# A two-layer streaming encoder on one core: the layer loop written out on four engines

## Chip, cores and metric

The kernel runs on one core of one Trainium2 chip. The metric is the device time of one execution in microseconds (us). Before the change the median of three runs is 2727.99 us, with runs from 2727.15 to 2732.45 us.

## What is computed

The reference is one inference step of a two-layer encoder over 512 prompt tokens and 64 sample tokens with 256 cached ones, model width 1024. Each layer normalises its input, projects it with one wide matrix, runs three token mixers beside each other (latent attention with 8 heads, retention with 4 heads, band attention with 8 heads and a learned bias), gates and merges them, then does a cross-attention into 256 memory tokens with 4 heads and a squared-ReLU MLP of width 4096. Cut to its frame:

```python
def trunk_layer(x, pos, l, P, mem_k, mem_v, past):
    u = rms_norm(x, P['g_pre_mix'][l])
    z = jnp.einsum('bsd,de->bse', u, P['w_in'][l])
    ...                                       # o_a latent, o_b retention, o_c band
    merged = gates[:, :, 0] * br_a + gates[:, :, 1] * br_b + gates[:, :, 2] * br_c
    x = x + rms_norm(jnp.einsum('bsd,de->bse', merged, P['w_out'][l]), P['g_post_mix'][l])
    u = rms_norm(x, P['g_pre_mem'][l])
    x = x + rms_norm(memory_attend(u, mem_k, mem_v, P['w_mem_q'][l], P['w_mem_o'][l]), P['g_post_mem'][l])
    u = rms_norm(x, P['g_pre_ff'][l])
    h = jnp.square(jax.nn.relu(jnp.einsum('bsd,df->bsf', u, P['w_up'][l])))
    x = x + rms_norm(jnp.einsum('bsf,fd->bsd', h, P['w_down'][l]), P['g_post_ff'][l])
```

The outputs are the new x of all tokens and, for each layer, the caches and states that the mixers leave.

## The kernel before, in words

All 576 tokens stay in the core's memory through both layers, features on the partitions. A weight is brought in as units of 128x1024 numbers: ScalarE issues the load (`load`, L694 to L697) and rounds the unit to a high part (`hi`, L699 to L701), GpSimd subtracts to get the low part (L682), and TensorE multiplies high by high, high by low and low by high. One such product of 128 output rows is a job: 8 steps of 3 weight tiles and 2 token halves, 48 matmuls on L371, in one of two PSUM slots. VectorE takes each job out of PSUM (`job`, L1010 to L1014), ScalarE does exponentials, squares, roots and sigmoids, SyncE issues the other loads and the stores.

Each engine has its own written-out program of one layer, and the order of the work is written by hand, with semaphores that count up through the whole run. Around it stands a loop on registers over the two layers, on TensorE (L299), ScalarE (L734), VectorE (L1006) and SyncE (L1554). The count that a wait looks for then depends on the register `l`, as in these lines:

```python
            with pe.Fori(0, DEPTH) as l:                                      # L299
                def slot():
                    pe.wait_ge(job_free, l * JOBS + at["job"] + n["job"] + 1)  # L305
                def unit():
                    pe.wait_ge(lo_done, l * UNITS + at["unit"] + n["unit"] + 3)  # L323
```

So the engine's sequencer first computes the count into a register (the profile shows these as ALU_OP or FUSED_REGOPS on the line of the wait) and then runs the instruction that waits. [...] A load or store whose place in HBM depends on `l` has register steps too (FUSED_REGOPS and MOVE on its line, as on L696, L1612 and L1614).

Inside a layer, the MLP runs in four chunks of 16 jobs. The first and the last are written out; the two in the middle are one body in an inner loop on TensorE (L659), ScalarE (L963) and VectorE (L1527). GpSimd has its own loop over all units (L685).

A layer ends with `update_x` (L1085 to L1104): VectorE adds the normed result to x in eight pieces, ScalarE rounds and squares each piece, TensorE sums the squares with ones (`stat`, L328 to L332; matmuls on L292), ScalarE takes the root (L715), VectorE inverts it (L1070). The next layer begins with a job on the new x (L523), whose output VectorE scales (`scale_job`, L1044) with that inverse.

Other lines that the prediction names: `invert` (L1067 to L1071) is a reciprocal and a drain; `maxima` (L1106 to L1126) waits for a loaded bias at the first tile of a band head (L1116) and then adds it (L1120); `load_mem` (L1611 to L1615) are SyncE's loads ahead of those of the memory tokens (L1625), which ScalarE squares (`square`, L758 to L762).

Of the kernel before, what the change touches and what calls it, by code (L numbers as in the profile page):

```python
# [14 lines left out]
DEPTH = 2  # L15
# [139 lines left out]
def build(nc, x_in, mem_in, w_in, ckv_in, kpe_in, state_in, bandk_in, bandv_in, memk_in, memv_in,  # L155
          bias_in, gain_in, gain_x_in, const_in, rope_in, mask_in, y_out, ckv_out, kpe_out, retp_out, rets_out,
          bandk_out, bandv_out, memk_out, memv_out):
    with ExitStack() as ctx:
# [117 lines left out]
        def counts(*names):  # L276
            return {k: AHEAD.get(k, 0) for k in names}
# [5 lines left out]
        def _(pe):  # L283
# [5 lines left out]
            def add_squares(k, kt, pieces=HALVES):  # L289

                for po, nn, so in pieces:
                    mm = pe.matmul(scores_ps[:, po:po + nn], ONES, SQ[:, k % 2, so:so + nn],  # L292
                                   start=(k == 0), stop=(k == kt - 1))
                mm.then_inc(sq_used, 1)

            for k in range(KT):
                pe.wait_ge(sq_ready, k + 1)
                add_squares(k, KT)
            with pe.Fori(0, DEPTH) as l:  # L299
                n = counts("job", "unit", "sq", "ready", "item")  # L300
                at = dict(job=0, unit=0)

# [100 lines left out]
                def turn(it, i, head):  # L403


                    pe.wait_ge(probs, l * ITEMS + it + 1)
                    pe.wait_ge(turned, l * ITEMS + it + 1)
                    for j, (c, _) in enumerate(head["tiles"][i][2]):
                        mm = pe.transpose(turn_ps[:, j * P:(j + 1) * P], PROB[:, it % 3, c:c + P], IDENT)  # L409
                    mm.then_inc(turn_done, 1)  # L410

                def weigh(it, i, head):

                    kts = head["tiles"][i][2]
                    pe.wait_ge(turned, l * ITEMS + it + 2)

                    pe.wait_ge(out_free, l * ITEMS + it + 1)
                    for j, (_, t) in enumerate(kts):
                        mm = pe.matmul(out_ps[:, 0:P], V[:, head["vs"], t, :], probT[:, j * P:(j + 1) * P],  # L419
                                       start=(j == 0), stop=(j == len(kts) - 1))  # L420
                    mm.then_inc(out_done, 1)
# [271 lines left out]
        def _(act):  # L693
# [15 lines left out]
            def root_of_sum(dst, features, w=NT):  # L709

                if w == NT:
                    dst, src = halves(dst), halves(scores_ps[:, :])[:, :, 0:HALF]
                else:
                    src = scores_ps[:, 0:w]
                act.activation(dst, src, ACT.Sqrt, bias=cst("eps"), scale=1.0 / features).then_inc(act_done, 1)  # L715
# [15 lines left out]
            act.wait_ge(c_loaded, 16)  # L731
            act.wait_ge(sq_used, KT + 2)
            root_of_sum(rstd[:, :], D)
            with act.Fori(0, DEPTH) as l:  # L734
                n = counts("job", "unit", "gate", "sq", "ask", "item")
                at = dict(job=0, unit=0)

# [246 lines left out]
        def _(dve):  # L984
# [18 lines left out]
            dve.wait_ge(act_done, 1)  # L1003
            v.reciprocal(rstd[:, :], rstd[:, :])
            dve.drain()
            with dve.Fori(0, DEPTH) as l:  # L1006
                n = counts("job", "gate", "ready", "ask", "done", "item", "store", "rounded")
                at = dict(job=0)

# [536 lines left out]
        def _(sp):  # L1546
# [4 lines left out]
                if i == 0:  # L1551
                    sp.dma_start(const[:, :], const_in).then_inc(c_loaded, 16)

            with sp.Fori(0, DEPTH) as l:  # L1554
                n = dict(store=0)

                def store(dst, src):
# [276 lines left out]
```

## Time and profile before

| what | us |
|---|---|
| median of three runs (lowest, highest) | 2727.99 (2727.15, 2732.45) |
| the profiled execution | 2735.7 |
| its span, from the first to the last instruction | 2733.9 |
| TensorE matmul busy | 2539.8 |
| TensorE weight load busy | 2408.9 |
| VectorE busy | 1462.7 |
| ScalarE busy | 798.6 |
| GpSimd busy | 829.5 |

The profile is of one execution, so durations are added up against its 2735.7 us. PE is TensorE's matmuls, PEld its weight loads, DVE is VectorE, ACT is ScalarE, POOL is GpSimd, SP is SyncE. A letter q behind an engine's name means its sequencer, which waits, computes on registers, branches and issues DMAs; this is not counted as busy. L305 is line 305 of the kernel. In the chain of waits "issue" is time in which the engine waited for nothing that the profile shows. The mean granted TensorE clock is 0.968 of the higher of its two levels.

### The profile page before, as it was taken

The page shows a single profiled execution, that of the slowest core. Times are in us where ns is not written, and L with a number is a line of the kernel's source. Part 1 is how long each engine was busy: PE and PEld are TensorE (multiplying, and loading weights), DVE is VectorE, ACT ScalarE, POOL GpSimd, SP SyncE. Part 2 cuts the span into 40 slices and gives each one's busy share as a digit, 9 for nine tenths or more (in the row PEclk, how much of TensorE's full clock was granted, in tenths as well). Part 3 has the DMA queues.
Part 4 walks back from the last instruction along what each step waited for, and adds up shares of the span by engine and source line. Part 5 has one row for each costly group of instructions (what it writes and reads, how often), then busy time and mean ns, then how long its engine had stood idle before and what let it go on. Part 6 is the DMA issues. An engine that isn't in the chain of part 4 may idle for free.

```text
span 2733.9 us, 46597 instructions
## 1 busy us (share of the span) xinstructions
PE 2539.8 (93%) x17836; PEld 2408.9 (88%) x17836; DVE 1462.7 (54%) x2248; ACT 798.6 (29%) x1432; POOL 829.5 (30%) x335
## 2 busy tenths in 40 slices
PE   8799999999989899999788999999999898999996
PEld 7689889889978799999687898898899787999995
DVE  5761564464564835335757516635646557254266
ACT  4442122344334311111324421223432433111112
POOL 3114223222423234334321232142134232343342
PEclk9999999999999999999889999999999999999998
DMA  4113113222212122222121121132232221222222
GB/s 143 42 33 103 47 49 95 67 88 90 79 65 90 54 78 86 85 77 85 62 78 42 58 85 47 42 101 76 76 93 78 65 91 53 80 86 85 77 86 81
DMA packets 65687, 204.73 MB, mean 75 GB/s; under 512 B 7936, under 2 KB 16000, under 8 KB 65360
## 3 DMA queue, kind: packets, MB, share of 16 engines
q10 hardware_dynamic: 47808, 174.08, 20.3%
q1 hardware_dynamic: 17680, 27.90, 3.1%
q8 instruction: 136, 2.23, 0.3%
q14 instruction: 63, 0.52, 0.1%
HBM read 190.93 MB, written 11.03 MB: 74 GB/s over the span
## 4 chain that ended last, share of the span: by engine, by line
PE 81%; DVE 9%; DVEq 5%; issue 2%; ACT 1%; DMA 1%; SPq 0%; ACTq 0%
PE job L371 68%; PE outp L419 4%; PE scores L399 3%; DVE rstd L1070 2%; DVEq L1097 2%; PE turn L409 1%; PE scores L292 1%; DVE arena L1061 1%; PE job L380 1%; DVEq L1133 1%; DVE rstd L1078 1%; DVEq L1243 1%; DVE x L1098 1%; DVEq L1076 1%; PE job L581 0%
## 5 line engine op out<-in xcount | busy, mean ns | idle before, releaser
L371 PE MATMUL job<-arena,w_hi 128*128 128x288 f32 (+1 forms) x9984 | 1818.4, 304 | 22.4 <-DVE q L1320 4.9
L371 PEld LDWEIGHTS job<-arena,w_hi 128*128 128x128 f32 x9984 | 1495.5, 191 | 69.4 <-issue 25.5
L682 POOL TENSOR_TENSOR w_lo<-raw,w_hi 128x1024 fp32r<-128x1024 f32 x331 | 829.3, 2505 | 1873.0 <-ACT w_hi L701 1873.0
L371 PE MATMUL job<-arena,w_lo 128*128 128x288 f32 (+1 forms) x4992 | 1086.8, 297 | 0.0
L371 PEld LDWEIGHTS job<-arena,w_lo 128*128 128x128 f32 x4992 | 816.7, 191 | 0.0
L701 ACT ACTIVATE w_hi<-raw 128x1024 fp32r<-128x1024 f32 x331 | 349.8, 1057 | 1123.3 <-PE job L371 924.9
L1044 DVE TENSOR_TENSOR tmp<-job,rstd 128x576 f32<-128x576 f32 x64 | 48.5, 757 | 233.1 <-PE job L371 232.5
L292 PE MATMUL scores<-q,const 128*128 128x288 f32 (+1 forms) x296 | 102.0, 482 | 72.3 <-ACT q L762 62.6
L419 PEld LDWEIGHTS outp<-probT,v 128*128 128x128 f32 x992 | 129.7, 191 | 42.7 <-ACT probT L794 29.1
L419 PE MATMUL outp<-probT,v 128*128 128x128 f32 x992 | 149.0, 281 | 18.4 <-DVE arena L1141 16.4
L1033 DVE CAST arena<-tmp 128x576 fp32r<-128x576 f32 x64 | 150.7, 2355 | 5.7 <-issue 1.2
L292 PEld LDWEIGHTS scores<-q,const 128*128 128x128 f32 x296 | 61.4, 224 | 95.9 <-ACT q L762 72.6
L1521 DVE TENSOR_TENSOR m<-job,m 128x576 f32<-128x576 f32 x48 | 36.4, 758 | 199.1 <-PE job L371 199.1
L399 PE MATMUL scores<-k,q 128*128 128x256 f32 (+9 forms) x320 | 112.9, 438 | 27.3 <-DVE q L1244 16.3
L800 ACT ACTIVATE arena<-outp 64x128 fp32r<-64x128 f32 (+3 forms) x200 | 52.5, 263 | 218.4 <-PE outp L419 215.5
L794 ACT ACTIVATE probT<-turn 128x256 f32<-128x256 f32 (+3 forms) x200 | 87.2, 436 | 90.5 <-PE turn L409 89.0
L1510 DVE SCALAR_TENSOR_TENSOR tmp<-job,rstd 128x576 f32<-128x576 f32 x64 | 48.5, 758 | 113.8 <-PE job L371 113.5
L1070 DVE RECIPROCAL rstd<-rstd 128x576 f32<-128x576 f32 x24 | 90.0, 3749 | 28.8 <-ACT rstd L715 25.0
L1039 DVE COPY m<-job 128x576 f32<-128x576 f32 x48 | 36.3, 756 | 127.6 <-PE job L371 127.6
L1134 DVE TENSOR_SCALAR prob<-prob,small 128x256 f32<-128x256 f32 (+4 forms) x200 | 91.9, 460 | 15.6
L1141 DVE TENSOR_TENSOR arena<-outp,arena 64x128 fp32r<-64x128 f32 (+3 forms) x200 | 55.0, 275 | 84.3 <-ACT arena L800 82.2
L409 PE MATMUL turn<-const,prob 128*128 128x128 f32 x496 | 88.4, 276 | 0.0
(157 smaller groups left out, 1707.5 us busy)
## 6 DMA issues: line engine op xcount, KB each, us to landing
raw<-in_w ACTq DMA_DIRECT2D x332, 512.0 KB, 3.5
bias<-in_bias SPq DMA_DIRECT2D x16, 256.0 KB, 2.8
x<-in_x SPq DMA_DIRECT2D x4, 576.0 KB, 9.3
cs<-in_rope SPq DMA_DIRECT2D x4, 576.0 KB, 4.2
out_o_bandk<-k SPq DMA_DIRECT2D x8, 288.0 KB, 3.2
out_o_bandv<-tmp SPq DMA_DIRECT2D x8, 288.0 KB, 3.3
out_y<-x SPq DMA_DIRECT2D x1, 2304.0 KB, 6.9
bias<-in_mem SPq DMA_DIRECT2D x8, 256.0 KB, 4.9
```

Source lines behind the costliest of these rows:

```text
L292: mm = pe.matmul(scores_ps[:, po:po + nn], ONES, SQ[:, k % 2, so:so + nn], start=(k == 0), stop=(k == kt - 1))
L371: mm = pe.matmul(ps[0:m, po:po + nn], w[:, s, c:c + m], x[:, k, so:so + nn], start=(k == 0 and w is WHI and x is hl[0]), stop=(k == kt - 1 ...
L399: pe.matmul(score_ps[s][:, 0:w], head["q"][0:rows, t0:t0 + P], K[0:rows, head["k"], c:c + w], start=True, stop=True).then_inc(score_done, 1)
L409: mm = pe.transpose(turn_ps[:, j * P:(j + 1) * P], PROB[:, it % 3, c:c + P], IDENT)
L419: mm = pe.matmul(out_ps[:, 0:P], V[:, head["vs"], t, :], probT[:, j * P:(j + 1) * P], start=(j == 0), stop=(j == len(kts) - 1))
L682: nc.gpsimd.tensor_tensor(WLO[:, u % RING, :], RAWS[:, u % RAW, :], WHI[:, u % RING, :].bitcast(F32), ALU.subtract).then_inc(lo_done, 1)
L701: act.activation(WHI[:, u % RING, :], RAWS[:, u % RAW, :], ACT.Copy).then_inc(hi_done, 1)
L794: act.activation(probT[:, 0:w], turn_ps[:, 0:w], ACT.Copy).then_inc(turned, 1)
L1033: v.tensor_copy(hi, src)
L1070: v.reciprocal(ap, ap)
L1134: v.tensor_scalar(PROB[:, it % 3, 0:w], PROB[:, it % 3, 0:w], small[:, s * 4 + 3:s * 4 + 4], None, ALU.mult).then_inc(probs, 1)
L1141: v.tensor_tensor(O_HL[1][o0:o1, ot, t0:t1], out_ps[o0:o1, c0:P], O_HL[0][o0:o1, ot, t0:t1].bitcast(F32), ALU.subtract).then_inc(out_free, 1)
```

## The change

The loop over the two layers is written out on TensorE, ScalarE, VectorE and SyncE: `l` is a number while the program is built, and each of these engines has two copies of the layer's instructions behind each other. Counts and places in HBM that depend on `l` alone become constants. The inner loop over the two middle MLP chunks stays a loop, once in each copy. GpSimd's program is as it was.

```diff
-            with pe.Fori(0, DEPTH) as l:
+            for l in range(DEPTH):
                 n = counts("job", "unit", "sq", "ready", "item")
...
-            with act.Fori(0, DEPTH) as l:
+            for l in range(DEPTH):
                 n = counts("job", "unit", "gate", "sq", "ask", "item")
...
-            with dve.Fori(0, DEPTH) as l:
+            for l in range(DEPTH):
                 n = counts("job", "gate", "ready", "ask", "done", "item", "store", "rounded")
...
-            with sp.Fori(0, DEPTH) as l:
+            for l in range(DEPTH):
                 n = dict(store=0)
```

## Rows read from the trace of the kernel before

**Rows 1.** The page: busy time of the engines, and the chain that ended last.
```profile
PE 2539.8 (93%) x17836; PEld 2408.9 (88%) x17836; DVE 1462.7 (54%) x2248; ACT 798.6 (29%) x1432; POOL 829.5 (30%) x335
...
PE 81%; DVE 9%; DVEq 5%; issue 2%; ACT 1%; DMA 1%; SPq 0%; ACTq 0%
```

**Rows 2.** Chain of waits from 1360 us, around the layers' border: start us, us, what.
```profile
1365.66 1.88 PE scores L292 x4
1367.53 2.72 issue
1370.25 24.89 PE job L371 x168
```

**Rows 3.** Single lines, L299 and L659: TensorE's branches; times are ns min/median/max, first and last start us.
```profile
L299 PEldq COMPARE_BRANCH  x2: 67/2057/4047, 1365.8 to 2720.3; - x2
...
L659 PEldq COMPARE_BRANCH  x4: 76/153/247, 1130.4 to 2587.3; - x4
```

**Rows 4.** Timelines of VectorE and ScalarE from 1367 us: start us, us, instruction [idle before].
```profile
1368.34 3.75 DVE L1070 RECIPROCAL rstd<-rstd 128x576 f32<-128x576 f32 x1 [2.46 <-ACT rstd L715]
1379.59 0.76 DVE L1044 TENSOR_TENSOR tmp<-job,rstd 128x576 f32<-128x576 f32 x1 [7.49 <-PE job L371]
...
1370.39 1.06 ACT L701 ACTIVATE w_hi<-raw 128x1024 fp32r<-128x1024 f32 x1 [2.08 <-issue]
1370.62 0.35 ACTq L696 DMA_DIRECT2D raw<-in_w  x1
1379.67 1.06 ACT L701 ACTIVATE w_hi<-raw 128x1024 fp32r<-128x1024 f32 x1 [8.21 <-PE job L371]
```

**Rows 5.** Windows: us, busy of PE, PEld, DVE, ACT, POOL, PEclk, DMA share, GB/s.
```profile
20.87:43.26 22.39, 22.39 (x169) 22.39 (x169) 12.03 (x10) 9.93 (x11) 14.01 (x6) 1.00 0.38 120
...
1370.25:1376.40 6.15, 6.15 (x26) 6.15 (x27) 1.85 (x1) 1.06 (x1) 2.37 (x1) 0.50 0.63 193
1376.40:1395.15 18.75, 18.75 (x145) 18.75 (x145) 8.33 (x9) 5.78 (x7) 6.98 (x3) 1.00 0.33 98
```

**Rows 6.** Single lines: register steps ahead of some waits on TensorE, VectorE and ScalarE.
```profile
L305 PEldq ALU_OP  x382: 32/32/32, 24.8 to 2683.3; - x191
...
L1013 DVEq ALU_OP  x474: 40/40/52, 30.6 to 2687.5; - x158
...
L744 ACTq ALU_OP  x322: 35/35/41, 30.7 to 2699.1; - x161
...
L1116 DVEq FUSED_REGOPS  x8: 46/46/64, 507.0 to 1968.5; - x8
L1116 DVEq EVENT_SEMAPHORE  x8: 21/21/21, 519.7 to 1978.8; - x8
```

**Rows 7.** Chain of waits in the MLP, TensorE's long piece across the first inner branch.
```profile
1124.97 20.13 PE job L371 x151
```

**Rows 8.** Chain of waits: the first and the last register step between a drain and VectorE's next work.
```profile
70.22 0.07 issue
70.29 0.04 DVEq L1013
70.33 0.04 issue
70.37 0.46 DVE q L1238
...
2290.25 0.04 issue
2290.29 0.04 DVEq L1013
2290.33 0.05 issue
```

**Rows 9.** Chain of waits from 507 us: a band head's first tile.
```profile
507.02 0.06 DVEq L1116
507.08 0.05 issue
507.13 0.29 DVE prob L1120
507.43 0.03 DVEq L1122
507.46 0.05 issue
507.51 0.30 DVE small L1124
```

**Rows 10.** Chain of waits from 644 us, SyncE's loads of the cross-attention.
```profile
645.58 0.03 SPq L1614
645.61 0.03 issue
```

**Rows 11.** DMA queues: TensorE's instructions come as packets of queue q8.
```profile
q8 instruction: 136, 2.23, 0.3%
```

## Prediction, made before the result was known

> **What bounds the kernel now.** I read the page first. TensorE's matmuls are busy for 93% of the span and the chain that ended last is 81% TensorE [rows 1], so an edit that shortens waits is worth only what it takes off this chain. "Issue", time in which nothing visible was waited for, is 2% of it, and VectorE's sequencer 5%. The change removes three kinds of thing: the branches back to the layer's start, register steps ahead of waits, register steps ahead of DMAs. So I looked for each on the chain: the border between the layers, then each kind of register step.
>
> At the border the chain shows one large piece. TensorE ends the last sum of squares at 1367.53, then 2.72 us pass as issue, then the first job of layer 2 starts [rows 2]. The single lines say why: the branch of L299 took 4047 ns the one time it was taken and 67 ns at the end, where it falls through. The inner loop's branch on L659 took at most 247 ns [rows 3], and TensorE ran on across it: a piece of 20.13 us from 1124.97 covers the branch at 1130.4 [rows 7].
>
> Elsewhere a register step takes 32 to 40 ns and there are hundreds [rows 6]: 382 of L305 alone would be 12 us, 474 of L1013 19 us. They cost this only where the engine stands idle meanwhile. In that long piece in the MLP TensorE never pauses, so its sequencer is ahead there. They show on the chain behind a drain, where the sequencer starts with nothing queued [rows 8].
>
> **The border.** Written out, the code runs on with no branch. TensorE could start at 1367.53: the last piece of x was ready before the last sum, the weights were loaded, and a PSUM slot was free. It gains 2.72 us [rows 2]. What else waits there? VectorE inverts until 1372.09 and then stands idle for 7.49 us until the first job is done at 1379.59 [rows 4]; starting TensorE 2.7 us earlier still leaves it almost 5 us. VectorE's own branch lies in that idle time and is worth nothing; the cover stays. ScalarE loses 2.08 us at its branch, with the next rounding at 1370.39, but then it waits 8.21 us for a job [rows 4]; nothing. SyncE's branch comes long before the layer's end; nothing.
>
> The clock decides how much of 2.72 us arrives. [...] The same 168 matmuls took 24.89 us [rows 2], against 22.39 us at 1.00 in layer 1 [rows 5], so this low stretch costs 2.5 us. If its end stays at 1376.40 while TensorE starts earlier, the time won is worked at half speed, and the gain is 1.36 us. If the low stretch ends as long after the start as now, it is 2.72. If without the stall there is no low stretch behind the border, 2.72 + 2.50 = 5.2. I take 2.7, the middle one, because the clock rose only 6.15 us after the work began, as if counted from it.
>
> [...]
>
> **Register steps on the chain.** Behind a drain, with a register step: 0.07 + 0.04 + 0.04 us to the next work [rows 8]. Without one: 0.05, as behind the drain of L1122 [rows 9]. That is 0.10 us each. I count 9 in each layer on the chain, 18 in all, the first at 70.29 and the last at 2290.29 [rows 8]: 1.8 us. At L1116 a wait remains, since two waits precede L1120; a step of 46 ns, on the chain [rows 9], becomes a plain wait as the one of 21 ns on the same line [rows 6], 0.025 us less on each of 8, 0.2 us. SyncE's loads for the cross-attention carry a MOVE of 0.03 and a gap of 0.03 to 0.04 us [rows 10], three a layer on the chain: 6 x 0.07 = 0.4 us. Together 2.4 us. Bounds: nothing, if TensorE or a neighbour becomes last at once wherever VectorE gets 0.1 us earlier; and about twice that, 4.8 us, if steps just off the chain count as well.
>
> ScalarE's register steps and address MOVEs per weight unit [rows 6] lie under the rounding of 1.06 us [rows 4] and in waits for jobs; nothing now, and the cover stays, as that rounding is unchanged. TensorE's own steps: nothing, by the unbroken MLP piece [rows 7].
>
> **What is added.** No wait is added and nothing is moved past a queue. The program is longer, but its instructions were fetched for layer 2 anyhow: 136 packets of queue q8, at 0.3% of the DMA engines [rows 11]. I cost that at nothing.
>
> **The sum.** 2.7 + 2.4 = 5.1 us. The profiled execution of 2735.7 us would become 2730.6; it stands 7.7 us above the median of 2727.99, and the same 5.1 us off the median give 2722.9. That is 0.19%; 0.2% of this kernel is 5.5 us, about what a measurement can tell from no change.
>
> **Rivals.**
>
> The clock comes back too. The low stretch behind the border goes with the stall: a further 2.5 us, 2720.4. For it: layer 1 had the same matmuls at 1.00 throughout [rows 5]. Against it: the work before the border, sums of 1.88 us among waits [rows 2], stays as it is. 0.22.
>
> Little arrives. The border gains at half clock only, 1.4 us, and of the register steps a quarter, 0.6 us: 2726.0. For it: VectorE's steps are 0.1 us each, small against other chains beside them. [...] 0.25. [...]
>
> [...] 0.08. [...]
>
> **How the numbers follow.** My forecast, 2722.9, gets 0.45. The range reaches from 2718 (border 5.2 and register steps 4.8, by the bounds) to 2728.5, which holds the case in which little arrives and a bad draw of the clock; it leaves out the slower case and the far tails. Faster by over 0.2%, below 2722.5: nearly all of the clock's case and somewhat under half of the forecast's, 0.40. Slower by over 0.2%, above 2733.4: the missing branch with low clock stretches elsewhere, 0.05. Within: 0.55.
>
> **What would show it.** Right: no issue piece over 0.2 us between the last sum of layer 1 and the first job of layer 2; no rows for L299's branch; L1013's register steps gone but for the inner loop; gaps of 0.05 us behind VectorE's drains; q8 with a few packets fewer. The forecast is wrong if TensorE waits at the border for VectorE, ScalarE or a load instead, if L659's branch shows 4 us, or if the granted clock in the first 25 us of layer 2 is 1.00 or stays low much longer.

## The result, and the profile after

The changed kernel takes 2710.98 us, median of five runs (2695.56 to 2712.35), against 2727.99 before: ratio 0.9929, interval 0.9909 to 0.9949. That is 17 us where 5.1 were forecast, below the range. The profiled execution is the lowest of the five (span 2693.8 us); the others have spans of 2708.6 to 2710.5, so some 15 us of this trace are a draw, and a repeat stands beside it below.

First the page of the changed kernel: busy time, chain, instruction queue.

```profile
PE 2509.1 (93%) x17836; PEld 2381.3 (88%) x17836; DVE 1468.8 (55%) x2248; ACT 797.1 (30%) x1432; POOL 830.9 (31%) x335
...
q8 instruction: 130, 2.13, 0.3%
...
PE 81%; DVE 12%; DVEq 3%; issue 1%; ACT 1%; DMA 1%; SPq 0%; ACTq 0%
```

Against [rows 1], issue on the chain is 1% and not 2, VectorE's sequencer 3% and not 5. But TensorE, with the same 17,836 matmuls, is busy for 30.7 us less. Work that was not changed became faster; some 10 us of it are a draw of this execution, the faster of two rates in one layer's feed-forward stage (last section). The chain of waits at the border:

```profile
1342.53 2.29 PE scores L292 x4
1344.82 22.86 PE job L371 x168
```

The issue piece of 2.72 us is gone, and the same 168 matmuls take 22.86 us and not 24.89 [rows 2]. The windows of this stretch say why: 0.50 at the start of layer 2 became 0.91 and 1.00 (columns as in [rows 5]).

```profile
1344.82:1350.00 5.18, 5.18 (x37) 5.18 (x37) 3.75 (x1) 1.69 (x2) 2.40 (x1) 0.91 0.35 104
1350.00:1367.67 17.67, 17.67 (x134) 17.67 (x133) 9.63 (x9) 5.66 (x7) 7.13 (x3) 1.00 0.49 146
```

The single lines: L299 has no row any more, the inner loop's branch stayed short, and of 474 register steps on VectorE's wait for a job 60 are left, those of the inner loop. On TensorE's L305 most register steps became waits in an instruction of their own (EVENT_SEMAPHORE, 90 on this line before).

```profile
L659 PEldq COMPARE_BRANCH  x4: 76/145/240, 1112.5 to 2546.7; - x4
...
L1013 DVEq ALU_OP  x60: 40/40/52, 1025.6 to 2542.8; - x60
...
L305 PEldq EVENT_SEMAPHORE  x336: 51/51/51, 24.4 to 2642.6; - x168
L305 PEldq ALU_OP  x60: 32/32/42, 1012.9 to 2540.3; - x60
```

So the steps stand where a count or a place depends on a register: the 382 ALU_OP of L305 [rows 6] became 60, and on ScalarE's loads (L696) 328 FUSED_REGOPS and 328 MOVE became 64 of each, the first at 1015.3, in the inner loop.

The rest of the gain is spread out. Windows of the kernel before over the retention stage (300 to 450), the branch behind it and band attention (450 to 770), and the latter again in layer 2 (1770 to 2110):

```profile
300.00:450.00 150.00, 141.02 (x913) 128.70 (x912) 90.73 (x142) 33.58 (x35) 37.62 (x15) 0.93 0.20 62
450.00:770.00 320.00, 307.85 (x2231) 295.69 (x2229) 163.04 (x308) 111.20 (x237) 94.14 (x38) 0.99 0.26 81
...
1770.00:2110.00 340.00, 327.93 (x2369) 315.39 (x2369) 170.62 (x321) 119.05 (x246) 101.49 (x40) 0.98 0.27 84
```

and of a repeat of the changed kernel (e9 below):

```profile
300.00:450.00 150.00, 142.29 (x966) 131.10 (x967) 91.88 (x142) 35.24 (x36) 40.01 (x16) 0.98 0.21 66
450.00:770.00 320.00, 305.40 (x2231) 292.53 (x2229) 165.46 (x309) 112.67 (x239) 96.76 (x39) 1.00 0.26 83
...
1770.00:2110.00 340.00, 320.44 (x2341) 307.78 (x2341) 176.14 (x323) 117.20 (x245) 102.57 (x41) 0.99 0.26 82
```

In the 150 us of the retention stage alone the mean granted clock rose from 0.93 to 0.98, and 53 more matmuls got done. But this stage varies from trace to trace of one program. e4 below turned out to be the changed program once more, and its trace has 0.93 there:

```profile
300.00:450.00 150.00, 142.28 (x923) 129.84 (x923) 90.77 (x141) 33.56 (x34) 38.40 (x15) 0.93 0.20 62
```

So what a kernel loses to the clock is read from means over many runs.

**How the runs are read from here.** Each run has its span and mean granted clock. Span x (1 - clock) is what it lost to the clock; time less that loss is the rest, work and stalls. Over 77 runs of the kernel before, in four batches, the mean time is 2726.5 us with a loss of 83.0; over 36 of the changed program, 2706.5 with 67.5 (standard errors of 1.1 us or less). So of 20.0 us, 15.5 are the clock and 4.5 the rest. Idle time in a stretch at half clock counts half in each, so the stalls are read more directly from a trace: the gaps between TensorE's matmuls, from the end of one to the start of the next, add up to 172.6 us before, and to 163.1 to 165.0 us in the five traces of the changed program. That is 7.6 to 9.5 us of stalls, where the forecast had 5.1; and the clock was left out of the forecast, but for the border.

### The profile page after: what moved, and what is told of

Read it like the earlier page. It is cut to its first block, busy times and chain, and to the rows that moved or that the text cites. A ratio compares the mean times of both kernels' runs of the same rounds, so it can differ in the third digit from the quotient of the medians.

```text
span 2693.8 us, 43443 instructions
## 1 busy us (share of the span) xinstructions
PE 2509.1 (93%) x17836; PEld 2381.3 (88%) x17836; DVE 1468.8 (55%) x2248; ACT 797.1 (30%) x1432; POOL 830.9 (31%) x335
## 4 chain that ended last, share of the span: by engine, by line
PE 81%; DVE 12%; DVEq 3%; issue 1%; ACT 1%; DMA 1%; SPq 0%; ACTq 0%
PE job L371 68%; PE outp L419 4%; PE scores L399 3%; DVE rstd L1070 2%; PE turn L409 1%; PE scores L292 1%; DVE x L1098 1%; DVE arena L1061 1%; DVEq L1097 1%; PE job L380 1%; DVE rstd L1078 1%; DVE arena L1141 1%; PE job L581 0%; DVE q L1081 0%; DVEq L1133 0%
## 5 line engine op out<-in xcount | busy, mean ns | idle before, releaser
L371 PE MATMUL job<-arena,w_hi 128*128 128x288 f32 (+1 forms) x9984 | 1799.6, 302 | 18.9 <-DVE q L1320 5.3
L371 PEld LDWEIGHTS job<-arena,w_hi 128*128 128x128 f32 x9984 | 1479.8, 190 | 63.6 <-issue 29.6
L371 PE MATMUL job<-arena,w_lo 128*128 128x288 f32 (+1 forms) x4992 | 1080.5, 295 | 0.0
L371 PEld LDWEIGHTS job<-arena,w_lo 128*128 128x128 f32 x4992 | 810.9, 189 | 0.0
L1044 DVE TENSOR_TENSOR tmp<-job,rstd 128x576 f32<-128x576 f32 x64 | 48.5, 758 | 225.2 <-PE job L371 224.9
L419 PEld LDWEIGHTS outp<-probT,v 128*128 128x128 f32 x992 | 129.2, 191 | 43.4 <-ACT probT L794 29.0
L419 PE MATMUL outp<-probT,v 128*128 128x128 f32 x992 | 148.4, 280 | 18.9 <-DVE arena L1141 16.9
L292 PE MATMUL scores<-q,const 128*128 128x288 f32 (+1 forms) x296 | 100.1, 475 | 70.4 <-ACT q L762 61.4
L292 PEld LDWEIGHTS scores<-q,const 128*128 128x128 f32 x296 | 61.2, 223 | 93.5 <-issue 52.8
L399 PE MATMUL scores<-k,q 128*128 128x256 f32 (+9 forms) x320 | 110.1, 428 | 26.5 <-DVE q L1244 15.2
L1141 DVE TENSOR_TENSOR arena<-outp,arena 64x128 fp32r<-64x128 f32 (+3 forms) x200 | 55.0, 275 | 82.3 <-ACT arena L800 80.0
```

Source lines behind the costliest of these rows:

```text
L371: mm = pe.matmul(ps[0:m, po:po + nn], w[:, s, c:c + m], x[:, k, so:so + nn], start=(k == 0 and w is WHI and x is hl[0]), stop=(k == kt - 1 ...
L399: pe.matmul(score_ps[s][:, 0:w], head["q"][0:rows, t0:t0 + P], K[0:rows, head["k"], c:c + w], start=True, stop=True).then_inc(score_done, 1)
L1141: v.tensor_tensor(O_HL[1][o0:o1, ot, t0:t1], out_ps[o0:o1, c0:P], O_HL[0][o0:o1, ot, t0:t1].bitcast(F32), ALU.subtract).then_inc(out_free, 1)
```

## The experiments

| kernel | ratio to before, 95% | mean us | lost to the clock | rest | gaps, one trace |
|---|---|---|---|---|---|
| before (77 runs) | 1 | 2726.5 | 83.0 | 2643.5 | 172.6 |
| changed (36 runs, with e1, e4, e9, e13) | 0.990 to 0.994 by batch | 2706.5 | 67.5 | 2638.9 | 163.1 to 165.0 |
| e2 TensorE alone written out | 0.9989 [0.9967, 1.0011] | 2722.5 | 81.6 | 2640.9 | 168.2 |
| e3 TensorE alone in its loop | 0.9972 [0.9956, 0.9989] | 2717.5 | 73.8 | 2643.8 | 168.7 |
| e5 two copies, all on registers | 0.9967 [0.9952, 0.9982] | 2717.8 | 76.9 | 2640.9 | 168.7 |
| e6 registers on VectorE | 0.9959 [0.9943, 0.9975] | 2714.1 | 72.1 | 2642.0 | 167.0 |
| e7 registers on ScalarE, SyncE | 0.9950 [0.9934, 0.9965] | 2713.5 | 68.3 | 2645.1 | 168.2 |
| e8 registers on TensorE | 0.9941 [0.9922, 0.9960] | 2710.5 | 70.0 | 2640.5 | 164.5 |
| e10 one met wait more | 0.9943 [0.9922, 0.9964] | 2711.7 | 73.6 | 2638.1 | 166.4 |
| e11, e15 three met waits more | 0.9954, 0.9949 | 2716.4 | 75.0 | 2641.4 | 164.3, 167.3 |
| e12 inner loops out too | 0.9921 [0.9904, 0.9938] | 2707.0 | 67.6 | 2639.3 | 163.8 |
| e14 TensorE's waits turned about | 0.9912 [0.9886, 0.9939] | 2705.7 | 70.8 | 2634.9 | 162.9 |
| e16 a met wait ahead of VectorE's | 0.9988 [0.9975, 1.0001] | 2723.8 | 79.2 | 2644.6 | 171.0 |

The standard error of a loss is 0.9 to 3.0 us in the rows with 5 to 12 runs. The gaps beside the sums of squares (L292) vary by up to 2 us among the traces of the changed program (66.1 to 67.9 us), so smaller differences between sums of gaps say little.

**Two copies as loops of one trip (e1 on four engines, e4 on TensorE).**

```diff
-            with pe.Fori(0, DEPTH) as l:
+            for l0 in range(DEPTH):
+              with pe.Fori(l0, l0 + 1) as l:
```

> The layer body stands twice in the program of all four engines, as in the changed kernel, but each copy is a loop of one trip, so that waits and sizes still come from registers: the far branch at the border goes, the register steps stay. Theory A (the register steps hold back TensorE often enough that its granted clock drops in the retention and band stages, and without them it does not): only the border is gained, 3 to 5 us, so about 2723 to 2725 us, and the stretches at a granted clock of 0.50 before 1300 us stay as in the kernel before (about 175 us of them in all). Theory B (all that counts is the border): about 2711 us, as the changed kernel. Theory C (which stretches fall to 0.50 hangs on the placement of the work in time, and any small shift moves them): some time between 2695 and 2730 us, with the sum of the stretches at 0.50 apart from both 175 and 125 us, by 0.5 us of time for each us of them.

> As the changed kernel, but TensorE's two copies are loops of one trip, so that TensorE alone still waits on registers. Theory A: TensorE's register steps are only some 10 of the 32 on the chain, so 2711 to 2716 us. Theory B: about 2711 us. Theory C: no order; between 2695 and 2730 us, in step with the sum of stretches at 0.50.

Measured: 0.9930 (0.9910 to 0.9951) and 0.9939 (0.9913 to 0.9965). It looks like theory B, but the layer's number had become a constant again. In e1 VectorE's wait for a job has 60 register steps, not 474:

```profile
L1016 DVEq ALU_OP  x60: 40/40/52, 1030.4 to 2560.3; - x60
```

So both runs are the changed program once more and told nothing between the theories. They serve as repeats. As such they bear on theory C: five measurements of one program lie between 0.9898 and 0.9939, so a kernel has a mean of its own, but which stretches are low differs from trace to trace (the retention stage above).

**One side at a time (e2, e3).** The line of the change on TensorE alone, or on the other three alone.

> Only TensorE's loop over the layers is written out; ScalarE, VectorE and SyncE keep theirs. Theory A: TensorE's own register steps and the border's branch on it go, those of the helpers stay; between the two kernels, about 2715 to 2722 us. Theory B: the branch that held TensorE at the border is TensorE's own, so about 2711 us unless VectorE's or ScalarE's branch takes its place (then about 2726). Theory C: no order; anywhere between 2695 and 2730 us, in step with the sum of stretches at 0.50.

> The complement: ScalarE, VectorE and SyncE are written out, TensorE keeps its loop. Theory A: the border's 2.7 us stay, the helpers' register steps go; about 2718 to 2724 us. Theory B: about 2728 us, as the kernel before. Theory C: no order, and the gains of this run and of the one with TensorE alone do not add up to the 17 us of the whole change.

At the border both did as forecast. With TensorE written out, the chain of e2 has no issue piece:

```profile
1366.14 1.94 PE scores L292 x4
1368.07 7.05 PE job L371 x53
```

With TensorE in its loop, e3 keeps it, 2.01 us behind a branch of 3747 ns (chain, then the single line):

```profile
1363.42 2.01 issue
1365.43 9.64 PE job L371 x51
```

```profile
L299 PEldq COMPARE_BRANCH  x2: 67/1907/3747, 1361.2 to 2702.9; - x2
```

So the stall at the border is TensorE's own branch, and no helper's branch takes its place. But e3, which keeps it, gained more than e2, which removes it: mean loss to the clock 73.8 against 81.6. Theory B, the border alone, falls. In time e2 (2722.5) and e3 (2717.5) just miss theory A's ranges. Together they gain 13.0 of the 20.0 us, with an error of some 2.5, so the two sides do not add up, as theory C had said; why is open.

**Two copies with true registers (e5).**

```diff
-            with pe.Fori(0, DEPTH) as l:
+            for l0 in range(DEPTH):
+                reg = pe.alloc_register(f"layer_{l0}")
+                pe.reg_mov(reg, l0)
+                l = pe.snap(reg, min_val=0, max_val=DEPTH - 1)
```

The same on the other three engines. This takes the far branch away and nothing else.

> Both copies of the layer stand in the program, so there is no far branch, and in each copy the layer's number is read from a register, so that every engine works out its waits and addresses as in the kernel before (the loop of one trip had been folded to constants and told nothing of this). Theory A (the register steps lengthen TensorE's stalls, and its clock falls more often for it): the border alone is gained, 3 to 5 us, ratio 0.998 to 0.999 (2722 to 2724 us), sum of TensorE's idle time about 169 us, mean granted clock of the runs about 0.970. Theory B (what counts is that the program runs straight on): ratio 0.993 as the changed kernel, idle about 164 us, clock about 0.975. Theory D (the steps cost what the forecast gave them and the clock moves by itself): 2.4 us above the changed kernel, ratio 0.994.

```profile
L1022 DVEq ALU_OP  x474: 40/40/52, 29.8 to 2667.4; - x158
```

The steps are all there. The mean is 2717.8 us, which splits the 20 us of the means: without the far branches 8.7 less than before (6.1 clock, 2.6 rest), without the register steps another 11.3 (9.4 clock, 2.0 rest), with errors of 1.5 to 2 us. The chip of e5 had no run of the changed program, but by ratio to before e5 (0.9952 to 0.9982) and e1 (0.9910 to 0.9951) lie apart. Theory A had 2722 to 2724, theories B and D 2711 and 2713; none is met. Where the far branches' 8.7 us lie isn't shown: e2, without TensorE's branch and its register steps, gained 4.0. In the retention stage e5's trace has about the clock of the kernel before, but so has e4's, so this window says nothing for theory A; the mean loss, 76.9 us against 67.5, does:

```profile
300.00:450.00 150.00, 141.14 (x907) 128.86 (x908) 89.92 (x141) 33.50 (x34) 37.01 (x15) 0.92 0.20 61
```

**Registers on one engine (e6, e7, e8).** The changed kernel with e5's lines on one engine, or on ScalarE and SyncE.

> The changed kernel, with VectorE alone on registers again. Theory A: VectorE is the helper that TensorE waits for most, so most of the 14 us go that the helpers' registers cost beside a written-out TensorE; ratio 0.996 to 0.998, clock 0.971 to 0.973. Theories B and D: 0.993 to 0.994.

> The changed kernel, with ScalarE and SyncE on registers again. Theory A: what VectorE's registers do not cost of the helpers' 14 us, ratio 0.994 to 0.996. Theories B and D: 0.993 to 0.994.

> The changed kernel, with TensorE alone on registers again, no far branch. On TensorE a release reaches the work after 113 ns through a register step and after 104 ns through a wait instruction of its own, so theory A gives it next to nothing: ratio 0.993 to 0.995, and of what TensorE's loop costs (9 us between the changed kernel and the one where TensorE alone keeps its loop) the branch is nearly all. If instead its registers are what costs, ratio 0.996 to 0.997.

VectorE costs 7.6 us in the mean, ScalarE with SyncE 7.0, TensorE 4.0; together 18.6, more than the 11.3 of all at once, with errors of 1 to 2 us each. No engine alone carries it, and none of the three shows in the clock beyond its scatter (losses of 68.3 to 72.1, the latter with an error of 2.7). In ratio e7 and e8 lie in theory A's ranges and e6 just below its own; e6 and e7 lie above the 0.993 to 0.994 of theories B and D.

**The inner loops too (e12).** The three inner loops as Python loops; their register offsets go.

> The changed kernel with the inner loops of the feed-forward stage written out too, so that no register is left on the four engines. There TensorE runs without stalls and the inner branches took 0.08 to 0.24 us each, so every theory gives 0 to 1 us: ratio 0.992 to 0.994. If the two rates of TensorE in that stage (130.0 and 133.3 ns a matmul at the same clock) hang on the loop, the faster one would hold in all runs: ratio 0.986 to 0.989.

0.9921, no different from the changed kernel: the steps that TensorE never waits for cost nothing that shows (0.5 us in the means, with an error of 2).

**More waits that are met (e10, e11, e15).** Behind each of VectorE's waits for a job or a root stand one or three waits on c_loaded, which was met at the start.

```diff
                     dve.wait_ge(job_done, l * JOBS + at["job"] + n["job"] + 1)
+                    more()
```

> The changed kernel with one more wait instruction on VectorE behind each of its waits for a TensorE job and for ScalarE's root, on a semaphore that was met at the start: no register is read, but VectorE's work starts some 0.07 us later after each release (93 against 23 ns). Theory A in its general form (what costs is that TensorE's stalls are longer, by whatever means, and its clock pays on top): 2 to 4 us more idle time than the changed kernel and clock 0.971 to 0.973, ratio 0.995 to 0.997. Theory E (the registers cost in some way of their own, not by longer stalls): ratio and clock as the changed kernel, 0.993 and 0.974.

> The same with three more waits, 0.2 to 0.25 us a release. Theory A: 6 to 10 us more idle time, clock 0.968 to 0.971, ratio 0.998 to 1.002, about the whole gain of the change lost again and more lost to the clock than to the idle time. If the clock does not follow the stalls, only the idle time is added: ratio 0.995 to 0.997 with clock 0.974.

> The kernel with three met waits behind each of VectorE's, once more. In the first run they ran ahead of the release and lengthened hardly a stall (0.2 us over 99 stalls), yet the time was 11 us above the changed kernel, nearly all of it lost to the clock. Theory A: that was chance, and it is within 4 us of the changed kernel of this batch. Theory F: it is again 8 to 14 us above, with a loss to the clock of 75 us or more.

The dose arrived in part. By the semaphore events of the trace the late wait stayed the instruction's own, and where VectorE waits for a release it still starts 23 ns after it. But behind a drain the added waits do delay it: from the drain of L1303 to the start of L1044 (lines of the changed kernel) it takes 0.11 us in e10 and 0.21 in e11 and e15, against 0.04 in e13. e10 lies at 2711.7 us, and e11 and e15 agree: 2716.4 us in the mean, 75.0 lost to the clock, against 67.5. Theory F's 75 us of loss and 8 us of time were just missed by e15 (73.3 and 7.5 over e13), theory A's 4 us clearly. Some stalls did grow: in e15 the one before L389's first matmul behind L566 is 1.28 us on average against 1.21 in e13, the one between L380 and L371 1.37 against 1.32. Without the gaps beside L292 the sums are 98.1 us in e11 and 99.3 in e15, against 96.2 to 97.7 in the changed program, more than the 0.2 us that the expectation has over 99 stalls. Whether this is enough for 7 us of clock is open.

**The late wait in an instruction of its own (e16, with e13 as its base).** Here the dose arrives, and no register is read: in the trace 290 of VectorE's releases went through a wait instruction, with 92 ns from release to work, where e13 has 11 of them.

```diff
+                    dve.wait_ge(c_loaded, 16)
                     dve.wait_ge(job_done, l * JOBS + at["job"] + n["job"] + 1)
```

The same ahead of the wait for act_done.

> The changed kernel a third time, as the base of this batch: ratio 0.990 to 0.995, loss to the clock (span times one minus the granted clock, mean of the runs) 65 to 72 us.

> The changed kernel with a met wait ahead of each wait of VectorE for a job or a root, so that the late one goes to an instruction of its own: 93 against 23 ns from release to work on VectorE, as a register step cost there (112), without any register. Theory A: 2 to 4 us more idle time than the changed kernel and 3 to 8 us more lost to the clock; ratio 0.995 to 0.998. Theory F: the idle time alone, ratio 0.994 to 0.995.

Ratio 0.9988 against 0.9928 of e13 on the same chip: nearly the whole gain is lost again, 15.6 us in the mean, of which 14.8 are clock (79.2 against 64.4). e10 has as many added waits, in the other order, and lies 12.1 us lower (error 3.4; on another chip, 0.9943 against 0.9988 by ratio), so it is the late release that costs, more than the added instruction. Behind a drain the wait costs the 0.07 us expected. The chain of e16 there, in layer 2, and that of the changed kernel:

```profile
1414.84 0.08 issue
1414.92 0.02 DVEq L1014
1414.94 0.04 issue
1414.98 0.46 DVE q L1240
```

```profile
1394.63 0.07 issue
1394.70 0.46 DVE q L1238
```

That is 0.14 us against 0.07; before, with a register step, it was 0.15 [rows 8]. At the same place of layer 1 it is 0.56 us in e16; single pieces longer by some 0.35 us stand at other places in other traces too, and what makes them is open. The gaps between TensorE's matmuls add up to 171.0 us against 163.1 in e13, 7.9 more; what lies in a low stretch of them counts half in the rest.

So later releases on VectorE lower TensorE's clock with no register in play, and the time lost, 15.6 us, is about twice what the gaps grew by. Theory F, the stall time alone, falls.

**Shorter stalls (e14).** TensorE's `weigh` waits for out_free first and turned second, and a job's slot is taken ahead of its weight unit.

```diff
-                    pe.wait_ge(turned, l * ITEMS + it + 2)
                     pe.wait_ge(out_free, l * ITEMS + it + 1)
+                    pe.wait_ge(turned, l * ITEMS + it + 2)
```

> The changed kernel with the order of two waits turned about on TensorE: out_free ahead of turned in weigh, and the wait for a free job ahead of the one for a unit of weights. Of two waits the one written first becomes the instruction's own, and in the changed kernel the late one stood second: 136 ns from release to matmul against 44 in about 44 stalls of the full-clock stretches. Theory A (the time, and the clock with it, follow the length of the stalls): 44 x 0.09 = 4 us less idle time and some of the clock with it, 4 to 9 us below the changed kernel, ratio 0.990 to 0.992 where the changed kernel has 0.9935. Theory F (the clock follows something else that the change did, not the length of the stalls): 4 us at most, loss to the clock as in the changed kernel.

The stalls aimed at did get shorter: the 52 gaps between L399 and L419 (lines of e13) add up to 12.21 us against 13.63 in e13. Timelines at the first heads, e13 and then e14: VectorE's L1141 (L1143) ends at 106.96 and TensorE starts at 107.11; in e14 it ends at 106.30 and TensorE starts at 106.36.

```profile
106.67 0.29 DVE L1141 TENSOR_TENSOR arena<-outp,arena 64x128 fp32r<-64x128 f32 x1
...
107.11 0.46 PE L419 MATMUL outp<-probT,v 128*128 128x128 f32 x2 [0.45 <-DVE arena L1141]
```

```profile
106.01 0.29 DVE L1143 TENSOR_TENSOR arena<-outp,arena 64x128 fp32r<-64x128 f32 x1
...
106.36 0.38 PE L421 MATMUL outp<-probT,v 128*128 128x128 f32 x1 [0.36 <-DVE arena L1143]
```

But the dose is small, where 4 us were expected: all gaps add up to 162.9 us against 163.1, and without those beside L292 to 94.7 against 97.0. 0.9912 (0.9886 to 0.9939) can't be told from e13's 0.9928 (0.9913 to 0.9943), and the loss to the clock did not fall (70.8 against 64.4, with errors of 3.0 and 2.0). So e14 decides nothing between theories A and F, and the link between stalls and clock is shown in one direction only. A possible reason, not tried: in latent and band attention, where these stalls lie, the changed kernel is hardly at the low clock any more (1.00 from 450 to 770 above), so little was left to win there.

**The base of the batch with e10 to e12 (e9).**

> The changed kernel once more, as the base of this batch: ratio 0.991 to 0.995, TensorE idle 164 us, mean granted clock 0.973 to 0.975.

0.9898 (0.9868 to 0.9929), the best of the five measurements of the changed program, which otherwise have 0.9928 to 0.9939.

## Why the prediction was wrong

- **The border, stall.** Right. The 2.72 us went, by TensorE's own branch (e2, e3), nothing took its place, and the helpers' branches were hidden. The gaps from L292 to L371 add up to 7.5 us before and to 4.7 to 5.0 in the changed program's traces.
- **The border, clock.** I chose the middle value, with the low stretch (0.50 from 1370.25 to 1376.40 [rows 5]) kept at its length. The rival was right: 24.89 became 22.86 us, a further 2.0.
- **Register steps, stall.** The unit was near: VectorE now starts 0.07 us behind a drain and not 0.15, so 0.08 us each and not 0.10. The sum was too small. The gaps between TensorE's matmuls are 168.7 us in e5 and 163.1 to 165.0 in the changed program, 4 to 6 us for the steps where 2.4 were forecast (in the rest 2.0 went, with an error of 2). And a term put at nothing was not nothing: ScalarE's steps, with SyncE's, cost 7.0 us in e7 over all runs of the changed program and 5.3 over e13. TensorE's own, put at nothing too, stand at 4.0 us in e8, with an error of 2.3. ScalarE's work starts 104 ns after its release through a register step and 23 without; in e5's trace 112 of its releases went through one (FUSED_REGOPS), in the changed kernel's 36. The 0.2 us at L1116 assume that one of its two waits stays in an instruction of its own. No run shows that term in time; the changed kernel's trace has 16 EVENT_SEMAPHORE of 21 ns on that line, where before it had 8 of them and 8 register steps of 46 ns.
- **The step that failed** is the sum of register steps, "0.10 us each ... 1.8 us", bounded by "about twice that, 4.8 us". It let the clock answer at the border and nowhere else. With the register steps 9.4 us of clock went and 2.0 of the rest; with the far branches 6.1 and 2.6. I had read the granted clock around the border only, and [rows 5] have a single stretch of 0.50; the window of 300 to 450 above, at 0.93, was there to be read: matmuls among stalls of about a microsecond ran in part at the low clock, a cost for which the sum had no term.
- **Slower by a missing inner branch.** Did not come. The case at 0.08 was that the inner branch (L659), at another place in each copy, takes 4 us, as the far one (L299) did at the border [rows 3]. It took 240 ns at most, over 1,536 instructions back, where the far one took 3747 ns in e3. What makes the one short and the other long no run shows.
- **What would show it.** No issue piece, no row of L299, 60 steps of L1013, 130 packets of q8 against 136 all came (q8 has 136 in e3 too, where TensorE keeps its loop, and 130 in e2, where it alone is written out). The line on the clock did as well: in the first 25 us of layer 2 it is near 1.00, which I had named as a sign that the forecast is wrong.

What is shown: far branches and register steps each carry part, most of it through the clock, and later releases on VectorE alone lower the clock. What is not: which stall decides which low stretch. The sum of the stalls alone does not decide it: e2, e3, e5 and e7 have gaps of 168.2 to 168.7 us and lose 81.6, 73.8, 76.9 and 68.3 us to the clock. So theory C, that the place of the work in time has a hand in it, is not ruled out. e9 and e12 have the same two stalls in the retention stage, within 0.02 us (timelines of TensorE, e9 and then e12):

```profile
313.49 1.24 PE L380 MATMUL job<-prob,const 128*128 128x288 f32 x4 [0.91 <-DVE prob L1383]
...
336.55 1.24 PE L380 MATMUL job<-prob,const 128*128 128x288 f32 x4 [0.99 <-DVE prob L1383]
```

```profile
313.43 2.29 PE L380 MATMUL job<-prob,const 128*128 128x288 f32 x4 [0.91 <-DVE prob L1375]
...
338.08 2.29 PE L380 MATMUL job<-prob,const 128*128 128x288 f32 x4 [1.01 <-DVE prob L1375]
```

Behind each, four matmuls take 1.24 us in e9, at a granted clock of 1.00, and 2.29 in e12, at 0.50. One trace is a draw; only means over runs compare kernels. What moves the clock from one value to the other no run shows.

## What to carry to other kernels

Read the granted clock of every stage before an edit that changes short stalls: where it is below 1.00 among stalls of about a microsecond, a saved tenth of a microsecond can bring about twice itself (here 20.0 us for 7.6 to 9.5 of stalls, 11.3 for 4 to 6, 15.6 for 7.9), and a wait ahead of a late one can take it away (e16). Judge such an edit by the mean loss to the clock over many runs, not by one trace. Ahead of an instruction that needs two semaphores, look which wait becomes its own and which one gets an instruction, and let the late one be its own: the reverse cost 15.6 us on VectorE (e16), while putting it right on TensorE gained nothing that could be told (e14).

## What was not expected of the hardware

- **The form of a wait sets its delay.** From the semaphore event to the work (on TensorE the weight load), as medians: 23 ns on VectorE and 42 on TensorE where the instruction waits itself, 93 and 104 through a wait instruction (10 and 46 releases in the changed kernel), 112 and 113 through a register step (46 and 22 before). Of two waits the first one written became the instruction's own and the later one went ahead of it: in e13 50 of TensorE's releases take 135 ns to the matmul and 82 take 43, and in e14, with the order turned about, it is 18 and 116; on VectorE see e16. A wait instruction can hold two waits: the met waits of e10, one each time, are 458 EVENT_SEMAPHORE on their line (L1010), and those of e15, three each time, are 964 and not three times 458.
- **Two steady rates at one clock.** In the feed-forward stage TensorE does 771 matmuls in 100 us in some executions and 752 in others, both at a granted clock of 1.00. Windows of the changed kernel, layers 1 and 2:

```profile
1000.00:1100.00 100.00, 100.00 (x771) 100.00 (x771) 44.21 (x40) 16.97 (x16) 40.43 (x16) 1.00 0.27 85
...
2350.00:2450.00 100.00, 100.00 (x752) 100.00 (x751) 44.23 (x40) 17.00 (x16) 39.96 (x16) 1.00 0.28 85
```

and of e5, where it is the other layer:

```profile
1000.00:1100.00 100.00, 100.00 (x752) 100.00 (x752) 43.11 (x39) 15.91 (x15) 39.41 (x16) 1.00 0.27 83
2350.00:2450.00 100.00, 100.00 (x771) 100.00 (x770) 44.20 (x40) 16.98 (x16) 40.56 (x17) 1.00 0.28 86
```

A layer of it is worth about 10 us (2.5% of some 400), and the repeat e9 shows it in neither layer, so it belongs to the run. It fits the scatter of the rest (2636.8 us in e9, 2643.8 in e13, one program) and the low time of the profiled execution. What sets it is open; e12 has both rates too, 772 and 752 matmuls in these windows, without any inner loop.
